# Load order of the last attention head, a moved halo group, held evacuations, row-wise second norm and 8,192-byte casting packets in an eight-core decoder layer

### What does this kernel compute?

```python
hcat = x @ w_in                      # 2048 -> 4608: q_d, k_d, v_d, u_sg, v_sg, q_m
o_dil = dilated_mixture_attn(heads(q_d), heads(k_d), heads(v_d), rel_bias)   # 8 heads, dilations 1, 4, 16
o_sg  = spatial_gating(gelu(u_sg), gelu(v_sg), ...)                          # 4 groups, 128-token chunks
o_mem = memory_cross_attn(q_m, mem, w_mem_kv)                                # 4 heads, 256 memory tokens
mix = concat([o_dil, o_sg, o_mem]) @ w_out                                   # 2048 -> 2048
x = layer_norm(ALPHA * x + mix, ln1_g, ln1_b)
f = (silu(x @ w_gate) * (x @ w_up)) @ w_down                                 # 2048 -> 5632 -> 2048
x = layer_norm(ALPHA * x + f, ln2_g, ln2_b)
```

### Which lines change?

- The last head: head 6's freed space takes wo0, xc0 and then wo1 (after xc0); wo2 and wo3 are issued only in head 7 and wait for that head's tables and gathered values; xr0 and xr1 are issued in head 7's first unit, not ahead of it. In every head the bias table is issued ahead of the gathered values that go with it.
- The second halo group of the value projection stands ahead of the memory keys, and the memory values behind the third.
- Casting DMAs may have a last dimension of 8,192 where it was 4,096.
- The evacuations of the first three gate/up units are held back behind the last transposes of x1; both transposed tiles use one pair of banks, and the second is put between gate and up of the third unit.
- For the second norm, Y is kept as whole token rows rather than column blocks: eight loads of one row block each, statistics over 512 columns, normalization and store in pieces of 1536 and 512 (last tile 1024, 512, 512) in place of 1024, 768 and 256. In the first norm, tiles 0 to 6 do two pieces and not three.

```diff
-        woc = [A(f"woc{c}", [128, 16, 512], BF16, off * K) for c, off in enumerate((48, 32, 0, 128))]
+        woc = [A(f"woc{c}", [128, 16, 512], BF16, off * K) for c, off in enumerate((48, 16, 0, 128))]
...
-        xc0 = A("xc0", [128, 8, 512], F32, 16 * K)
+        xc0 = A("xc0", [128, 8, 512], F32, 32 * K)
...
-        Y0 = A("Y0", [128, 8, 256], F32, 120 * K)
-        Y1 = A("Y1", [128, 4, 8, 256], F32, 64 * K)
-        Y5 = A("Y5", [128, 8, 768], F32, 172 * K)
+        Y0 = A("Y0", [128, 2048], F32, 120 * K)
+        Y1 = A("Y1", [128, 4, 2048], F32, 64 * K)
+        Y5 = A("Y5", [128, 3, 2048], F32, 172 * K)
...
+        ln2b = A("ln2b", [128, 2048], F32, 196 * K)
...
         def cast_dma(out_ap, in_ap):
-            return lambda e: e.dma_start(out=out_ap, in_=in_ap, max_dma_last_dim=4096)
+            return lambda e: e.dma_start(out=out_ap, in_=in_ap, max_dma_last_dim=8192)
...
         run_all(halo_groups(0))
         load_qk(0)
+        run_all(halo_groups(1))
+        load_ring(1, d_winsg, 2)
         run_all([km_group(h) for h in range(4)])
         load_kv(2)
         load_kv(3)
-        run_all(halo_groups(1))
-        load_ring(1, d_winsg, 2)
-        run_all([vm_group(mt, pi) for pi in range(2) for mt in range(2)])
         run_all(halo_groups(2))
         load_ring(2, d_winsg, 3)
+        run_all([vm_group(mt, pi) for pi in range(2) for mt in range(2)])
         run_all([qm_group(h, tb, 1) for h in range(2) for tb in range(2)])
...
         def load_V1(h):
+            S.dma("sp", plain_dma(T1[:, :], bass.AP(d_g, 3 * h * GROW, [[1, 128], [1, 256]])),
+                  "s_t1", reads=["g"], writes=["T1"])
             S.dma("sp", plain_dma(Vt[:, 0:9, :], vsrc(h, 1920, [[256, 128], [128 * 256, 9], [1, 128]])),
                   "s_v1", reads=VD[h // 2], writes=["Vt1"])
-            S.dma("sp", plain_dma(T1[:, :], bass.AP(d_g, 3 * h * GROW, [[1, 128], [1, 256]])),
...
         def load_V16(h):
-            S.dma("sp", [plain_dma(Vt[:, 21:37, :], vsrc(h, 0, [[16 * 256, 128], [256, 16], [1, 128]]))]
-                  + [plain_dma(Vt[64 * ci:64 * ci + 64, 37:45, :], vsrc(h, 2048 + ci, [[16 * 256, 64], [2 * 256, 8], [1, 128]]))
-                     for ci in range(2)], "s_v16", reads=VD[h // 2], writes=["Vt16"])
             off = (3 * h + 2) * GROW
             S.dma("sp", [plain_dma(T16h[:, :], bass.AP(d_g, off + 64, [[1, 128], [1, 64]])),
                          plain_dma(T16o[0:64, 64:128], bass.AP(d_g, off + 192, [[1, 64], [1, 64]])),
                          plain_dma(T16o[64:128, 0:64], bass.AP(d_g, off + 192, [[1, 64], [1, 64]]))],
                   "s_t16", reads=["g", "T16o0"], writes=["T16h"])
+            S.dma("sp", [plain_dma(Vt[:, 21:37, :], vsrc(h, 0, [[16 * 256, 128], [256, 16], [1, 128]]))]
+                  + [plain_dma(Vt[64 * ci:64 * ci + 64, 37:45, :], vsrc(h, 2048 + ci, [[16 * 256, 64], [2 * 256, 8], [1, 128]]))
+                     for ci in range(2)], "s_v16", reads=VD[h // 2], writes=["Vt16"])
...
-        freed = [(1, ["xTh3"], ["wo0"], lambda: load_wo(0)), (2, ["xTh2"], ["wo1"], lambda: load_wo(1)),
-                 (3, ["xTh1"], [f"xc0_{t}" for t in range(8)], load_xc0), (4, ["xTh0"], ["wo2"], lambda: load_wo(2)),
-                 (8, ["ring0", "ring1"], ["wo3"], lambda: load_wo(3))]
+        XC0 = [f"xc0_{t}" for t in range(8)]
+        freed = [(1, ["xTh3"], ["wo0"], lambda: load_wo(0)), (2, ["xTh2"], XC0, load_xc0),
+                 (3, ["xTh1"], ["wo1"], lambda: load_wo(1, ["xc0_0"])), (4, ["xTh0"], ["wo2"], None),
+                 (8, ["ring0", "ring1"], ["wo3"], None)]
...
             if h < 7:
                 stream = Stream(qk_groups(h + 1))
             else:
-                S.alias(["QT0", "QS0", "KN0", "KH0", "KO0"], ["xr0", "xr1", "xr0b", "xr1b"])
-                load_xr(0)
-                load_xr(1)
                 stream = Stream([wo0_group(t) for t in range(8)])
             n = len(units)
             for i, (pS, pPV) in enumerate(units):
                 if h == 7 and i == 0:
                     pend()
                     head_recip()
+                    for c in (2, 3):
+                        load_wo(c, ["Vt4", "T4", "Vt16", "T16h"])
+                    S.alias(["QT0", "QS0", "KN0", "KH0", "KO0"], ["xr0", "xr1", "xr0b", "xr1b"])
+                    load_xr(0)
+                    load_xr(1)
                 pS()
...
             x, xn_ = xb[t % 2], f"xb{t % 2}"
-            pieces = [(xc0[:, t, :], slice(0, 512), [f"xc0_{t}"]), (xr[t % 3][:, 0:768], slice(512, 1280), [xn]),
-                      (xr[t % 3][:, 768:1536], slice(1280, 2048), [xn + "b"])]
+            pieces = [(xc0[:, t, :], slice(0, 512), [f"xc0_{t}"])]
+            if t < 7:
+                pieces.append((xr[t % 3][:, :], slice(512, 2048), [xn, xn + "b"]))
+            else:
+                pieces += [(xr[t % 3][:, 0:768], slice(512, 1280), [xn]), (xr[t % 3][:, 768:1536], slice(1280, 2048), [xn + "b"])]
...
-        def tr1_tile(t):
+        def tr1_tile(t, banks=(None, None)):
             for half in range(2):
-                b = nextbank()
+                b = nextbank() if banks[half] is None else banks[half]
...
-        S.alias([f"wo{c}" for c in range(3)] + [f"xc0_{t}" for t in range(8)], HT[:64])
+        for names, f_ in ((["wo2"], 0), (["wo1"], 8), (XC0, 16), (["wo0"], 24)):
+            S.alias(names, HT[2 * f_:2 * f_ + 16])
...
-        def load_Y(c):
-            S.dma("sp", plain_dma(Yt(c), x1_v[:, :, c * 256:(c + 1) * 256]), f"s_y{c}", reads=X1D, writes=[f"Y{c}_{t}" for t in range(8)])
+
+        def Yr(t):
+            return Y0[:, :] if t == 0 else Y1[:, t - 1, :] if t < 5 else Y5[:, t - 5, :]
+
+        def Yn(t, lo=0, n=2048):
+            return [f"Y{c}_{t}" for c in range(lo // 128, (lo + n) // 128)]
+
+        def load_Y(t):
+            S.dma("sp", plain_dma(Yr(t), d_x1.ap()[t * 128:(t + 1) * 128, :]), f"s_y{t}", reads=[f"x1d{t}"], writes=Yn(t))
...
         load_gu(2)
-        gu_unit(0, 0)
-        gu_unit(1, 0)
-        tr1_tile(6)
-        gu_unit(2, 0)
-        tr1_tile(7)
+        held = []
+        gu_unit(0, 0, held=held)
+        gu_unit(1, 0, held=held)
+        tb_ = (nextbank(), nextbank())
+        tr1_tile(6, tb_)
+        gu_unit(2, 0, lambda: tr1_tile(7, tb_), held)
+        for ev in held:
+            ev()
         gu_unit(0, 1)
         load_gu(3)
...
+        for t in range(1, 8):
+            load_Y(t)
...
+        def ln2_part(t, lo, n):
+            mv, mn, ap, names = mv_d[:, t, :], f"mv2_{t}", Yr(t)[:, lo:lo + n], Yn(t, lo, n)
+            norm_g(ap, mv, ln2g[:, lo:lo + n], names, mn)
+            norm_b(ap, ap, mv, ln2b[:, lo:lo + n], names, names, mn)
+            S.dma("sp", plain_dma(d_out.ap()[t * 128:(t + 1) * 128, lo:lo + n], ap), "s_out", reads=names, is_output=True)
...
         def ln2_B(t):
             recip(mv_d[:, t, :], f"mv2_{t}")
-            ln2_part(t, Y1[:, :, t, :], 256, 1024, ln2b1, [f"Y{c}_{t}" for c in range(1, 5)])
-            ln2_part(t, Y5[:, t, :], 1280, 768, ln2b5, [f"Y{c}_{t}" for c in range(5, 8)])
+            for lo, n in ((0, 1536),) if t < 7 else ((0, 1024), (1024, 512)):
+                ln2_part(t, lo, n)
...
         def ln2_C(t):
-            ln2_part(t, Y0[:, t, :], 0, 256, ln2b0, [f"Y0_{t}"])
+            ln2_part(t, 1536, 512)
...
-                run_all([wd_group(t, [(wdb[c % 2], 256)], [f"wd{c % 2}"], Yt(c)[:, t, :], [f"Y{c}_{t}"], [c])])
+                run_all([wd_group(t, [(wdb[c % 2], 256)], [f"wd{c % 2}"], 256 * c, 256, c // 2 if c % 2 else None)])
```

More of the change, by code:

```diff
@@ L260, in build_program @@
         wdb = [A("wdA", [128, NF, 256], BF16, 128 * K), A("wdB", [128, NF, 256], BF16, 150 * K)]
-        Y0 = A("Y0", [128, 8, 256], F32, 120 * K)
-        Y1 = A("Y1", [128, 4, 8, 256], F32, 64 * K)
-        Y5 = A("Y5", [128, 8, 768], F32, 172 * K)
+        Y0 = A("Y0", [128, 2048], F32, 120 * K)
+        Y1 = A("Y1", [128, 4, 2048], F32, 64 * K)
+        Y5 = A("Y5", [128, 3, 2048], F32, 172 * K)
         wd6 = [A("wd6a", [128, NF, 128], BF16, 128 * K), A("wd6b", [128, NF, 128], BF16, 139 * K)]
         ln2g = A("ln2g", [128, 2048], F32, 128 * K)
[L266 to L270, removed]
+        ln2b = A("ln2b", [128, 2048], F32, 196 * K)
+        stats_d = A("stats_d", [128, 8, 4, 6], F32, 204 * K)
+        mv_d = A("mv_d", [128, 8, 4], F32, 205 * K)
         psf = [st.enter_context(nc.psum_tensor(f"psf{i}", [128, 512], F32)) for i in range(8)]
@@ L357, in norm_b @@
                                                          op0=ALU.mult, op1=ALU.add),
-                 reads=list(names) + [mn, "ln_b", "ln_b5"], writes=out_names)
+                 reads=list(names) + [mn, "ln_b"], writes=out_names)
         XTO = [f"xTo_{s}" for s in range(9)]
@@ L597, in load_V1 @@
         def load_V1(h):
+            S.dma("sp", plain_dma(T1[:, :], bass.AP(d_g, 3 * h * GROW, [[1, 128], [1, 256]])),
+                  "s_t1", reads=["g"], writes=["T1"])
```

(42 more changed lines are left out.)

### Where does the old version spend its time?

One profiled execution on the slowest core, in us unless ns is written; L12 is line 12 of the kernel. 1 busy time (PEld: TensorE's weight loads), 2 busy tenths in 40 slices (PEclk: granted clock), 3 DMA queues, 4 the chain that ended last, 5 costly groups with the idle time before them and its releaser, 6 DMA issues.

```text
span 1692.0 us, 27740 instructions; the slowest of 8 cores (1676.6 to 1692.0 us)
## 1 busy us (share of the span) xinstructions
PE 1619.5 (96%) x11126; PEld 1008.9 (60%) x11126; DVE 492.1 (29%) x797; ACT 271.4 (16%) x468; POOL 95.8 (6%) x136
## 2 busy tenths in 40 slices
PE   4999899999999959998999999999999999999996
PEld 2788787455555534444444444444444478888995
DVE  0062110156556525982000001000000011111158
ACT  0210011244444411342000000000000000000000
POOL 3100000000000100000010010000000000011000
PEclk9999999999999989999999999999999999999998
DMA  9999734335433794654449467444444364445553
GB/s 145 156 174 173 131 66 79 47 60 83 78 69 68 117 193 116 187 159 100 81 76 151 79 99 126 78 75 75 75 75 75 50 190 70 69 69 79 83 140 141
DMA packets 150151, 175.91 MB, mean 104 GB/s; under 512 B 54627, under 2 KB 99299, under 8 KB 149644
## 3 DMA queue, kind: packets, MB, share of 16 engines
q0 software_dynamic: 63168, 114.30, 43.2%
q1 hardware_dynamic: 86860, 59.85, 13.5%
HBM read 265.31 MB, written 23.11 MB: 170 GB/s over the span
## 4 chain that ended last, share of the span: by engine, by line
PE 84%; DMA 7%; DVE 3%; SPq 2%; issue 1%; POOL 1%; ACT 0%; DVEq 0%; ACTq 0%; POOLq 0%
PE psf L340 62%; PE psf L1123 16%; DMA ring<-winsg 3%; DMA kvs<-wkv 2%; SPq L294 2%; DMA trilf<-tril 1%; DMA T<-gtab 1%; DVE Y L351 1%; PE psf L854 1%; PE psf L682 1%; PE psf L681 1%; DVE Y L356 1%; PE psf L705 0%; PE psf L707 0%; PE psf L708 0%
## 5 line engine op out<-in xcount | busy, mean ns | idle before, releaser
L340 PE MATMUL psf<-x1T,gu 128*128 128x512 bf16 x2816 | 611.0, 380 | 4.6 <-ACT x1T L1011 4.6
L340 PEld LDWEIGHTS psf<-x1T,gu 128*128 128x128 bf16 x2816 | 276.0, 98 | 338.4 <-issue 8.4
L1037 DVE TENSOR_TENSOR hTa<-psf,sgt 128x512 bf16<-128x512 f32 x64 | 44.2, 691 | 391.1 <-PE psf L340 384.3
L340 PE MATMUL psf<-xTo,ring 128*128 128x512 bf16 x640 | 153.6, 379 | 0.0
L1034 ACT ACTIVATE sgt<-psf 128x512 f32<-128x512 f32 x88 | 52.6, 597 | 538.9 <-PE psf L340 536.8
L340 PE MATMUL psf<-xTh,ring 128*128 128x512 bf16 x512 | 127.1, 379 | 0.0
L1123 PE MATMUL psf<-wdB,hTa 128*128 128x256 bf16 x1024 | 117.0, 273 | 0.0
L340 PE MATMUL psf<-ring,xTh 128*128 128x256 bf16 x1024 | 112.4, 273 | 0.0
L340 PEld LDWEIGHTS psf<-ring,xTh 128*128 128x128 bf16 x1024 | 100.2, 98 | 11.8
L1123 PEld LDWEIGHTS psf<-wdB,hTa 128*128 128x128 bf16 x1024 | 99.9, 98 | 11.4
L340 PEld LDWEIGHTS psf<-xTo,ring 128*128 128x128 bf16 x640 | 60.5, 99 | 55.8
(11 more groups left out here) (153 smaller groups left out, 1412.4 us busy)
## 6 DMA issues: line engine op xcount, KB each, us to landing
gu<-wgu POOLq DMA_DIRECT2D x44, 1024.0 KB, 9.0
wdB<-wd POOLq DMA_DIRECT2D x16, 704.0 KB, 14.9
wdA<-wd POOLq DMA_DIRECT2D x12, 704.0 KB, 15.0
xTh<-xTh POOLq DMA_DIRECT2D x8, 1024.0 KB, 50.8
ring<-winqk POOLq DMA_DIRECT2D x8, 1024.0 KB, 11.2
woc<-wout POOLq DMA_DIRECT2D x8, 1024.0 KB, 34.1
Y<-x1d SPq DMA_DIRECT2D x8, 1024.0 KB, 13.3
vd<-vst SPq DMA_DIRECT2D x96, 64.0 KB, 8.0
```

What stands on the lines that cost most here:

```text
L340: return [(lambda e, ps, k=k: e.matmul(ps, lhsT=lhs(k), rhs=rhs(k), start=(k == 0), stop=(k == n - 1))) for k in range(n)]
L1037: S.op("dve", lambda e: e.tensor_tensor(out=hT_ap(f_, slice(tb * 512, (tb + 1) * 512)), in0=ps, in1=sgt[tb][:, :], op=ALU.mult), reads=[bn ...
```

### How long did it take before?

| | before |
|---|---|
| time, median of 3 (lowest to highest) | 1694.79 us (1692.38 to 1695.87) |
| profiled execution, its own time | 1693.83 us |
| span of its slowest core (5) | 1692.0 us |
| spans of all cores | 1676.6 to 1692.0 us |
| TensorE busy | 1619.5 us (96%) |
| VectorE, ScalarE, GpSimd busy | 492.1, 271.4, 95.8 us |
| mean granted TensorE clock, core 5 | 0.987 |
| casting queue (q0) | 63,168 packets, 114.30 MB, 43.2% of 16 engines |
| plain queue (q1) | 86,860 packets, 59.85 MB, 13.5% |

### Faster or slower?

Change in run time: -1.1%.

| | before | after |
|---|---|---|
| time | median 1695.3 us | 1672.57, 1676.05, 1678.08 us |
| ratio to before, 95% interval | | 0.9887 [0.9862, 0.9912] |
| spans of cores 0, 1, 2, 3 in the profile | 1689.8, 1682.1, 1689.3, 1678.0 us | 1666.0, 1662.7, 1662.6, 1665.8 us |
| TensorE busy / idle, core 0 | 1616.2 / 73.6 us | 1608.3 / 57.7 us |
| casting queue, core 0 | 63,168 packets, 42.8% of 16 engines | 33,344 packets, 41.8% |

The kernel is faster by 1.13%, about 19 us: 0.9887 x 1695.3 = 1676 us.

The account below looks back on a forecast made before the run. TensorE was taken to bound the kernel, busy 1619.5 of 1692.0 us. Terms 6.6 + 15 + 4 + 2 + 0.5 = 28 us off 1694.8 make 1667, shaded to 1669 us, range 1657 to 1684.

Parts of the forecast that it names:

- Last head: Last head's wait for pT: tables first and half the output weights later give back 12 us of wait and 3 of clock.
- the second half of the output weights: Last head: wo2 and wo3 start late and take 29 us with xr0 and xr1, about the time left before output projection.
- Memory keys: Memory keys: 32 matmul groups instead of 16 between the load of kvs and its first reader remove the 6.6 us wait.
- Held evacuations: First gate/up units: holding evacuations back wins 4 of the 4.6 us that TensorE waits for x1T.
- Larger packets: First wait of 21.3 us, ending with a DMA stream that fills its engines: 2 us gained, an estimate.
- worst case: wo2 and wo3 land 25 us late, larger packets delay small tables and first stream another 10; about 1701 us; slower 0.06.
- Second norm: End of kernel, TensorE idle 16.5 us in the last 52: VectorE's work per tile nearly as large, 0.5 us off.

### Why was the prediction right, and where it was not?

The kernel was forecast at 1669 us, from terms that sum to 28 us saved; it took 1676, with 19 saved, a ratio of 0.9887 [0.9862, 0.9912]. The main cause of the gain is the last head's load order: put alone into the kernel before, it took 18.7 us off (ratio 0.989 [0.9846, 0.9933]). The step that failed is the term for the larger packets, which had the wrong sign: the forecast gave them 2 us of gain, and in the changed kernel they cost 12 us (0.9887 with them, 0.9816 without). Two other terms were too small, the last head's (18.7 us for 15) and the second norm's (4.5 for 0.5), and made up for over half of that; that the total came within 7 us of the forecast is in part luck.

- **Last head.** Forecast: TensorE idles because the bias tables land late among the output weights, and tables first would give 12 us of wait and 3 us of clock. The mechanism held and the term was small: 18.7 us alone. In that run the tables landed after 12.0 us and not 24.6 on core 0, the wait for pT fell from 17.1 us there to nothing, on every core, and core 0's granted clock in the stage rose from 0.82 to 1.00 (0.95 on the slowest core). The order has several parts, of which tables first is one; they were not run apart. The forecast also had the second half of the output weights (wo2 and wo3, loaded behind the rest) arrive just in time, after 29 us. That held with the larger packets: in the changed kernel TensorE waited 1.3 to 1.7 us for output weights on cores 0 to 3. With small packets throughout it waited up to 13.2 us, longest on the slowest core.
- **Memory keys.** Forecast 6.6 us from one core's wait (by core it was nothing to 6.6 us); the halo group moved alone gave 5.3 us (0.9969 [0.9956, 0.9982]), and the wait was gone.
- **Held evacuations.** Forecast 4 us; alone they gave 5.6 us (0.9967 [0.9951, 0.9984]). Behind the wait of 4.6 us the granted clock had fallen too: between 745 and 800 us it was 0.94 before, and 1.00 with the held evacuations alone and in the changed kernel.
- **Larger packets.** The forecast reasoned from the first wait of 21.3 us, which ends with a saturated casting stream. That wait did not move (21.9 us after, on core 0). What became slower is what shares the engines: 64 KB of gating constants landed after 35.9 us and not 25.7, VectorE stood 15.0 us and not 6.8 at the operation that reads them, its value evacuations behind that operation began 8 us late, and between 60 and 180 us TensorE waited 12.2 us for value tiles to leave PSUM (7.1 by VectorE, 5.1 by ScalarE, whose buffers had to be stored first). With packets of 4,096 again for only the loads ahead of the attention heads, that wait was 0.5 us and the kernel took 1655 us, in a single execution. The forecast did name a loss of 10 us from larger packets that hold up the small table loads and the first stream, but only in its worst case and not in the sum.
- **Second norm.** Forecast 0.5 us, because VectorE's work per tile stays nearly as large and the same columns stand behind the last matmul. That was too small. From the end of the last matmul to the end of the span it is 16.4 us before and 11.9 after on core 0, and the same everywhere: 16.4 to 16.9 us on every core of the five traces with the old norm, 11.8 to 12.4 on every core of the three with the new one, so about 4.5 us. Before, VectorE took 7.8 us for each tile of 128 tokens and TensorE 7.3; VectorE fell behind, and evacuated the last tile 5.3 us after its last matmul. After, VectorE needs some 7.1 us, waits 0.2 us for TensorE at each tile and takes the last one at once. From the start of that evacuation to the end of the span nothing is gained (11.1 us before, 11.8 after); the gain lies ahead of it.

The lines of core 0 that show it, the last matmuls of the last two tiles and VectorE's evacuations (start us, us, what; in brackets the wait just before and its releaser), before:

```profile
1664.64 1.47 PE L1123 MATMUL psf<-wdB,hTb 128*128 128x256 bf16 x12
...
1671.90 1.47 PE L1123 MATMUL psf<-wdB,hTb 128*128 128x256 bf16 x12
...
1670.84 0.55 DVE L1128 SCALAR_TENSOR_TENSOR Y<-Y,psf 128x384 f32<-128x384 f32 x1
...
1678.66 0.55 DVE L1128 SCALAR_TENSOR_TENSOR Y<-Y,psf 128x384 f32<-128x384 f32 x1
```

and after:

```profile
1645.40 1.47 PE L1131 MATMUL psf<-wdB,hTb 128*128 128x256 bf16 x12
...
1652.66 1.47 PE L1131 MATMUL psf<-wdB,hTb 128*128 128x256 bf16 x12
...
1646.99 0.55 DVE L1138 SCALAR_TENSOR_TENSOR Y<-Y,psf 128x384 f32<-128x384 f32 x1 [0.17 <-PE psf L1131]
...
1654.25 0.56 DVE L1138 SCALAR_TENSOR_TENSOR Y<-Y,psf 128x384 f32<-128x384 f32 x1 [0.17 <-PE psf L1131]
```

The three parts that were run alone sum to 29.6 us, 34 with the second norm as read from the traces; the changed kernel with small packets saved 31.2. The difference lies within the interval of the last head's order alone. The norms were not run alone, and what the first norm's fewer pieces are worth is not known.

### What carries over to other kernels?

When small transfers and a bulk stream share full DMA engines, price a change of the bulk packets by what it does to the small ones, and look for an in-order engine that waits for one of them: here 10 us more on 64 KB of constants, with some slower stores behind them, went with 12 us of TensorE's waiting. Put the small loads that start a stage ahead of bulk loads that are wanted later, and hold the bulk back until the small ones have landed. A packet size can be right for one stage and wrong for another, so set it by stage. Compare the time per tile of each engine in the last stage, even where one looks idle enough: VectorE half a microsecond slower per tile than TensorE was 5.3 us late at the last one, and 0.7 us less work per tile took that away.

### What did the runs show of the hardware that was not expected?

Packets of nearly twice the mean size made the casting queue take a smaller share of the engines (on core 0 41.8% of the span with 33,344 packets, 45.1% with 63,168 in the kernel that differs in nothing else) and still did not shorten the first, saturated load: TensorE's first wait on core 0 was 21.5 us before, 21.9 after and 22.7 with the packets alone. In the last head, in its new order, the larger packets did help their own stream: with small packets ahead of the heads in both, TensorE's wait for the output weights was at most 4.3 us on any core with large ones from the heads on, and up to 13.2 with small ones.
